# Turning the first layer input raw, with the row scale in the matmul and the gain in the copies

## The chip, the cores and the metric

The kernel runs on the eight cores of one Trainium2 chip, each core on its own 32 of the 256 tokens; every core reads all weights itself and no core talks to another. The metric is the device time in microseconds of the slowest core: 873.33 as the median of three runs (870.73 to 877.61).

Engines in what follows: PE is the matmul engine (TensorE; PEld its weight loads), DVE is VectorE, ACT is ScalarE, POOL is GpSimd, SP is the sync engine, which here only issues DMAs. SPq and ACTq mark DMA issues of those two engines.

## The reference

One decoder layer (DEPTH is 1) on a 256 x 2048 input in f32. Only the first step concerns the change:

```python
def rmsnorm(x, g):
    xf = x.astype(jnp.float32)
    y = xf * lax.rsqrt(jnp.mean(xf * xf, axis=-1, keepdims=True) + RMS_EPS)
    return (y * g.astype(jnp.float32)).astype(x.dtype)
...
        h = rmsnorm(x, g[0])
        proj = h @ w_in[l]
        aq, ak, av, fz, iv, qz, gz = jnp.split(proj, split_idx, axis=-1)
```

After it come dilated attention and a gated recurrence (HGRN2) over the split projections, an output projection, cross-attention into 256 memory tokens, and a SwiGLU feed-forward of width 5632; each sub-layer is normalised before and after and added to the residual.

## The kernel before

**Weights.** All weights are streamed once, in f32, in granules of 128 partitions x 2048 (1 MB each; the last feed-forward step has smaller ones). SP issues one DMA for each granule, in the order in which PE uses them, into a ring of RING = 11 slots (line 309). Before it issues granule n it waits at line 305 until the slot is free (granule n - 11 used by PE, a count of `granule_used`), and at line 307 until granule n - 4 has landed (`on_the_way`, 3 to 5 by the place in the stream). The first eleven granules wait for neither. Three granules of the output projection go to a spare place in `early`, and the two halves of `mem` go to `rows` later. The stream is 285 MB in all.

**Head of the program.** SP issues two DMAs for the two 128-token halves of x (line 283) and goes straight on to the granules. ACT issues six small reads (lines 754 to 759): the norm weight of x as one row, the masks, the relative bias, the one-hot distance table, the other norm weights, and the selection matrix. PE spreads the mask rows (line 409), spreads the norm weight over all partitions by 1-row matmuls into four banks (line 354), and copies this core's own tokens of x for the residual (line 420). ACT squares and sums each half of x (line 740) and gets the reciprocal root (lines 745 and 747). DVE multiplies x in place by the spread norm weight (line 1003); then DVE (line 1008) and ACT (line 774) scale the two halves by the reciprocal root. PE transposes the result by 128x128 blocks in eight groups h0 to h7 of four (line 338), and ACT (line 706) and DVE (line 946) copy them in turn into `h_t`, the transposed h. The scaled rows of x stay in `rows` and are used again by `sum_rows` in the attention stage.

**The heads.** For each of eight heads PE then runs: two or three granules of q (line 360), a granule of the output gate (line 444), a granule of the forget gate (line 460), and a small matmul that spreads one of the other norm weights (line 471). ACT takes the exponential of the forget gate of each head (line 803) and copies the spread weights (line 807). After head 3 DVE adds 1 to four heads' values (line 1027, `forget_sums(0)`), and after head 5 ACT takes their log, which starts DVE's scans (line 1033). Then come the keys and values of both head groups (lines 367, 389, 518), the output projection, cross-attention and feed-forward. The order on each engine is the order of the code; nothing is scheduled by a planner.

## Time and profile before

| | |
|---|---|
| device time, median of three runs | 873.33 us (870.73 to 877.61) |
| span of the profiled execution, slowest core | 859.1 us (cores 854.8 to 859.1) |
| PE busy | 612.0 us, 71% |
| DVE, ACT, POOL busy | 74.0, 66.8, 2.8 us |
| share of the 16 DMA engines, slices 2 to 39 of 40 | 9 tenths or more in each |
| read from HBM | 285.34 MB |

The device time of a run is longer than a span from first to last instruction; of the profiled execution only its span is given, 859.1 us, 14.2 us under the median of the three runs. Times in the trace count from the start of the span. The page's line on the chain of work that ended last shows which resource the end depends on, and the busy shares by slice show where each engine works. In the view of windows, PEclk is the share of full speed that TensorE's clock was granted.

### The profile page before, as it was taken

The numbers are of one execution on the slowest core, as the hardware profiler recorded it, in microseconds if no ns is written. First come the engines' busy times: TensorE is split into PE (matmuls) and PEld (weight loads), VectorE is DVE, ScalarE is ACT, GpSimd is POOL, SyncE is SP. The second block draws the span as 40 slices with busy tenths as digits, with TensorE's granted clock in tenths as the row PEclk, the third lists the DMA queues.
The fourth block names the chain that finished last, engine by engine and source line by source line (L and its number), as shares of the span: only waits on it lengthen the run. The fifth ranks groups of instructions, "written<-read, shape, count | busy, mean of one in ns | idle before, by whom it ended". The sixth has DMA issues, their size and how long they took to land.

```text
span 859.1 us, 8512 instructions; the slowest of 8 cores (854.8 to 859.1 us)
## 1 busy us (share of the span) xinstructions
PE 612.0 (71%) x3727; PEld 233.6 (27%) x3727; DVE 74.0 (9%) x146; ACT 66.8 (8%) x129; POOL 2.8 (0%) x14
## 2 busy tenths in 40 slices
PE   4997898999567665976656666646666655658786
PEld 1664677787011121711001000100000010002342
DVE  2100057122011100100000000000000000000000
ACT  3200032221030100100010000000000000000000
POOL 1000000000000000000000000000000000000000
PEclk9998999999556777875556555565555565557999
DMA  8999999999999999999999999999999999999996
GB/s 273 337 349 344 326 342 340 341 322 334 343 343 332 332 343 345 341 333 335 341 343 343 331 343 340 347 325 345 339 348 330 343 336 340 336 331 341 341 300 239
DMA packets 42101, 286.41 MB, mean 333 GB/s; under 512 B 4742, under 2 KB 6347, under 8 KB 10444
## 3 DMA queue, kind: packets, MB, share of 16 engines
q1 hardware_dynamic: 41378, 285.37, 98.3%
q8 instruction: 29, 0.48, 0.2%
q10 hardware_dynamic: 688, 0.51, 0.2%
q14 instruction: 6, 0.05, 0.0%
HBM read 285.34 MB, written 0.26 MB: 332 GB/s over the span
## 4 chain that ended last, share of the span: by engine, by line
DMA 93%; PE 5%; SPq 1%; issue 0%; ACT 0%; DVE 0%; DVEq 0%
DMA ring<-in_w_gu 23%; DMA ring<-in_w_down 16%; DMA ring<-in_w_gu_last 10%; DMA ring<-in_w_cq 7%; DMA ring<-in_w_cv 6%; DMA ring<-in_w_co 6%; DMA ring<-in_w_ck 6%; DMA ring<-in_w_q 5%; DMA ring<-in_w_f 4%; DMA ring<-in_w_out 4%; DMA ring<-in_w_av 4%; PE bank L460 3%; DMA ring<-in_w_hv 2%; DMA ring<-in_w_k 1%; SPq L309 1%
## 5 line engine op out<-in xcount | busy, mean ns | idle before, releaser
L657 PE MATMUL bank<-ring,early 128*32 128x512 f32 (+1 forms) x768 | 162.5, 941 | 101.5 <-DMA ring<-in_w_gu 71.9
L360 PE MATMUL bank<-ring,early 128*32 128x512 f32 x600 | 119.8, 891 | 63.3 <-DMA ring<-in_w_down 35.5
L657 PEld LDWEIGHTS bank<-ring,early 128*32 128x32 f32 x768 | 19.4, 137 | 241.4 <-DMA ring<-in_w_gu 166.9
L460 PE MATMUL bank<-h_t,ring 128*128 128x256 f32 x256 | 60.0, 395 | 5.4 <-DMA ring<-in_w_f 5.3
L360 PEld LDWEIGHTS bank<-ring,early 128*32 128x32 f32 x600 | 14.7, 130 | 152.6 <-DMA ring<-in_w_down 73.0
L460 PEld LDWEIGHTS bank<-h_t,ring 128*128 128x128 f32 x256 | 49.9, 197 | 15.9 <-DMA ring<-in_w_f 7.3
L389 PE MATMUL bank<-att_t,rows 128*128 128x128 f32 x320 | 38.6, 283 | 1.6 <-DVE att_t L946 0.6
L389 PEld LDWEIGHTS bank<-att_t,rows 128*128 128x128 f32 x320 | 37.9, 199 | 2.4 <-DVE att_t L946 0.8
L367 PE MATMUL bank<-ring,early 128*32 128x512 f32 x128 | 22.9, 797 | 18.3 <-DMA ring<-in_w_ck 17.5
L664 PE MATMUL bank<-ones,consts 128*128 128x256 f32 x132 | 34.4, 396 | 0.0
L664 PEld LDWEIGHTS bank<-ones,consts 128*128 128x128 f32 x132 | 23.3, 189 | 21.4 <-issue 19.1
L360 PE MATMUL bank<-ring,mix_t 128*32 128x512 f32 x104 | 19.9, 872 | 11.4 <-DMA ring<-in_w_out 11.0
L367 PE MATMUL bank<-ring,wide_t 128*32 128x512 f32 x128 | 20.8, 770 | 10.1 <-DMA ring<-in_w_cv 10.1
L931 ACT ACTIVATE early<-bank 128x512 f32<-128x512 f32 (+1 forms) x3 | 1.7, 562 | 302.3 <-PE bank L657 302.3
L1187 DVE TENSOR_TENSOR early<-bank,early 128x512 f32<-128x512 f32 (+1 forms) x3 | 1.9, 647 | 254.0 <-ACT early L931 254.0
L376 PE MATMUL bank<-h_t,wide_t 128*128 128x256 f32 x96 | 22.6, 385 | 0.0
L980 DVE TENSOR_TENSOR early<-bank,gains 128x512 f32<-128x512 f32 x3 | 2.1, 692 | 202.2 <-ACT q_rows L740 202.2
L376 PEld LDWEIGHTS bank<-h_t,wide_t 128*128 128x128 f32 x96 | 17.6, 190 | 5.6 <-issue 3.6
L338 PE MATMUL bank<-consts,rows 128*128 128x128 f32 x64 | 13.0, 361 | 3.7 <-DVE rows L1008 3.1
L354 PE MATMUL bank<-early,ones 1*128 1x512 f32 x16 | 15.3, 1096 | 0.0
L360 PE MATMUL bank<-ring,h_t 128*32 128x512 f32 x128 | 15.1, 597 | 0.0
L740 ACT ACTIVATE q_rows<-bank 128x512 f32<-128x512 f32 (+1 forms) x5 | 2.3, 468 | 154.8 <-PE bank L360 79.2
(146 smaller groups left out, 298.2 us busy)
## 6 DMA issues: line engine op xcount, KB each, us to landing
ring<-in_w_gu SPq DMA_DIRECT2D x64, 1024.0 KB, 12.3
ring<-in_w_down SPq DMA_DIRECT2D x43, 1024.0 KB, 12.1
ring<-in_w_gu_last SPq DMA_DIRECT2D x32, 768.0 KB, 11.8
ring<-in_w_q SPq DMA_DIRECT2D x16, 1024.0 KB, 13.4
ring<-in_w_cq SPq DMA_DIRECT2D x16, 1024.0 KB, 12.6
ring<-in_w_ck SPq DMA_DIRECT2D x16, 1024.0 KB, 12.2
ring<-in_w_cv SPq DMA_DIRECT2D x16, 1024.0 KB, 12.2
ring<-in_w_co SPq DMA_DIRECT2D x16, 1024.0 KB, 12.3
```

The costliest lines, as they stand in the source:

```text
L309: sp.dma_start(ring[:, n % RING, 0:source.shape[-1]], source).then_inc(granule_landed[n % RING], DMA)
L338: mm = nc.tensor.transpose(turned[at][:, n * P:(n + 1) * P], source, ident)
L354: return nc.tensor.matmul(to, ones[0:1, 0:P], rhs, start=start, stop=stop)
L360: mm = nc.tensor.matmul(tile(to, j), operand, w[:, j * NB:(j + 1) * NB], start=first, stop=last)
L367: mm = nc.tensor.matmul(tile(to, j), operand[:, OWN * j:OWN * (j + 1)], w[:, j * NB:(j + 1) * NB], start=first, stop=last)
L376: mm = nc.tensor.matmul(to[:, 0:SEQ], wide_t[:, c, :], h_t[:, c, :], start=c == 0, stop=c == DC - 1)
L389: mm = nc.tensor.matmul(big[n][:, i * P:(i + 1) * P], rows[:, t, c * P:(c + 1) * P], att_t[:, g % 2, t * P:(t + 1) * P], start=t == 0, sto ...
L460: mm = nc.tensor.matmul(big[1 + h % 2][:, 0:SEQ], w[:, c * P:(c + 1) * P], h_t[:, c, :], start=c == 0, stop=c == DC - 1)
L657: mm = nc.tensor.matmul(tile(to[half], k, width), op_t[:, i, OWN * j:OWN * (j + 1)], w[:, k * width:(k + 1) * width], start=c == 0, stop=c ...
L664: nc.tensor.matmul(big[3][:, 0:SEQ], ident, ones[:, :], start=True, stop=True)
L740: nc.scalar.activation(scratch, source, ACT.Square, accum_out=to_col).then_inc(squared, 1)
L980: nc.vector.tensor_tensor(tmp, y, gains[:, k, :], ALU.mult).then_inc(post_scaled, 1)
```

## The change

x lands in its own place in `early` (`x_in`) and stays there. Each half's reciprocal root is computed as soon as that half is squared. DVE multiplies the identity by it (`diag`), and PE multiplies the raw x blocks by that diagonal matrix, which transposes and scales at once; eight banks hold the eight groups. The norm weight is read a second time as 16 rows of 128, transposed to columns (`g_t`), and multiplied in by the copies to `h_t`. Fourteen matmuls on constants (`warm`) run ahead. The spreading of the norm weight over the partitions and the making of the scaled rows move into heads 1 to 4. Five of the small reads go from ACT to SP, between x and the first granule, one of them as two pieces; both reads of x's norm weight are with ACT.

```diff
+        x_in = early[:, 4608:4608 + KT * D].rearrange("p (t n) -> p t n", t=KT)
+        diag = att_t[:, 0, :].rearrange("p (t n) -> p t n", t=KT)
+        g_in = q_rows[0:DC, 0:P]
+        g_row_x = rows[0:1, 0, :]
+        gain_in = early[0:TILES, 2048:2048 + GAIN_HG * NB]
+        hg_in = mix[0:TILES, 0:2, :].rearrange("p g d -> p (g d)")
...
+        h_bank = [*big, *turned, *big[0:2]]
...
             for t in range(KT):
-                sp.dma_start(rows[:, t, :], d["x_rows"][t]).then_inc(x_landed[t], DMA)
+                sp.dma_start(x_in[:, t, :], d["x_rows"][t]).then_inc(x_landed[t], DMA)
+            sp.dma_start(level_mask[0:OWN, :], d["consts"][0:OWN, 3 * P:]).then_inc(mask_rows_landed, DMA)
+            sp.dma_start(rel[0:REL_BUCKETS, :], d["rel_bias"]).then_inc(rel_landed, DMA)
+            sp.dma_start(onehot[:, :], d["onehot"]).then_inc(onehot_landed, DMA)
+            sp.dma_start(gain_in, d["gain_rows"][:, 0:GAIN_HG * NB]).then_inc(gain_landed, DMA)
+            sp.dma_start(hg_in, d["gain_rows"][:, GAIN_HG * NB:]).then_inc(hg_gain_landed, DMA)
+            sp.dma_start(sel[:, :], d["sel"]).then_inc(sel_landed, DMA)
             for g, source in enumerate(stream):
...
+            def warm(n):
+
+                for _ in range(n):
+                    nc.tensor.matmul(turned[0][:, 0:SEQ], ones[:, 0:P], ones[:, :], start=True, stop=True)
+
+            pe.wait_ge(ones_set, 1)
+            warm(WARM[0])
+            pe.wait_ge(ident_made, 1)
+            pe.wait_ge(g_cols_landed, DMA)
+            nc.tensor.transpose(low[:, 0:DC], g_in, ident[0:DC, 0:DC]).then_inc(g_cols_turned, 1)
+            warm(WARM[1])
+            for u in range(KT * BC):
+                t, q = divmod(u, BC)
+                if q == 0:
+                    pe.wait_ge(diag_ready, t + 1)
+                if u >= 6:
+                    pe.wait_ge(h_copied[u % 2], 1)
+                for i in range(BC):
+                    c = BC * q + i
+                    mm = nc.tensor.matmul(h_bank[u][:, i * P:(i + 1) * P], x_in[:, t, c * P:(c + 1) * P], diag[:, t, :],
+                                          start=True, stop=True)
+                mm.then_inc(h_turned, 1)
+
+            pe.wait_ge(g_cols_ready, 1)
+            for j in range(TILES):
+                mm = nc.tensor.matmul(tile(low, j), ident[:, P - OWN:P], x_in[:, 1, j * NB:(j + 1) * NB],
+                                      start=True, stop=True)
+            mm.then_inc(own_turned, 1)
+
             pe.wait_ge(same_made, TILES)
             pe.wait_ge(mask_rows_landed, DMA)
...
                 mm.then_inc(granule_used, 1)
 
-            pe.wait_ge(x_gained, KT * BC)
+            for parity in range(2):
+                pe.wait_ge(h_copied[parity], BC)
             for h in range(HEADS):
                 w = granule(G_F[h])
                 if h >= 2:
                     pe.wait_ge(fz_exp, h - 1)
                 for c in range(DC):
-                    if h == 0 and c % 2 == 0:
@@ -468,9 +484,27 @@
                         pe.wait_ge(own_ready, 1)
                     else:
                         pe.wait_ge(gain_copied, h)
-                    nc.tensor.matmul(low[:, 0:GAIN_W[h]], sel[:, :], gain_in[:, h * NB:h * NB + GAIN_W[h]],
-                                     start=True, stop=True).then_inc(gain_spread, 1)
+                        if h == GAIN_HG:
+                            pe.wait_ge(hg_gain_landed, DMA)
+                    row = hg_in if h == GAIN_HG else gain_in[:, h * NB:(h + 1) * NB]
+                    nc.tensor.matmul(low[:, 0:GAIN_W[h]], sel[:, :], row, start=True, stop=True).then_inc(gain_spread, 1)
+                if h == 0:
+
+                    pe.wait_ge(rel_landed, DMA)
+                    pe.wait_ge(onehot_landed, DMA)
+                    pe.wait_ge(rel_one_set, 1)
+                    pe.wait_ge(masks_copied, 1)
+                    nc.tensor.matmul(mid[0:HEADS, 0:DISTANCES], rel[:, :], onehot[:, :], start=True, stop=True).then_inc(beta_done, 1)
+                if 1 <= h <= BC:
+
+                    if h == 1:
+                        pe.wait_ge(beta_copied, 1)
+                        pe.wait_ge(g_x_landed, DMA)
+                    else:
+                        pe.wait_ge(x_rows_ready, KT * (h - 1))
+                    spread(mid[:, :], g_row_x[:, (h - 1) * NB:h * NB]).then_inc(g_x_spread, 1)
                 if h == 6:
+                    pe.wait_ge(x_rows_ready, KT * BC)
                     pe.wait_ge(q_rows_ready, 1)
...
@@ -751,31 +785,27 @@
                 act.wait_ge(summed, sum_count(name))
                 rstd(name, D, mid[:, 0:1], norm_col[name])
 
+            act.dma_start(g_in, d["g_x"].rearrange("o (c p) -> (o c) p", p=P)).then_inc(g_cols_landed, DMA)
             act.dma_start(g_row_x, d["g_x"]).then_inc(g_x_landed, DMA)
-            act.dma_start(level_mask[0:OWN, :], d["consts"][0:OWN, 3 * P:]).then_inc(mask_rows_landed, DMA)
-            act.dma_start(rel[0:REL_BUCKETS, :], d["rel_bias"]).then_inc(rel_landed, DMA)
-            act.dma_start(onehot[:, :], d["onehot"]).then_inc(onehot_landed, DMA)
-            act.dma_start(gain_in, d["gain_rows"]).then_inc(gain_landed, DMA)
-            act.dma_start(sel[:, :], d["sel"]).then_inc(sel_landed, DMA)
             nc.scalar.preload_act_table_set("natural_log_exp_and_others")
 
             act.wait_ge(ones_set, 1)
             for t, scratch in ((0, wide[:, :]), (1, wide_t[:, :, :].rearrange("p c n -> p (c n)"))):
                 act.wait_ge(x_landed[t], DMA)
-                square(f"x{t}", rows[:, t, :], sq_x[:, t:t + 1], scratch)
-            act.wait_ge(squared, square_count("x1"))
+                square(f"x{t}", x_in[:, t, :], sq_x[:, t:t + 1], scratch)
+                act.wait_ge(squared, square_count(f"x{t}"))
+                rstd(f"x{t}", D, sq_x[:, t:t + 1], rstd_x[:, t:t + 1])
             act.dma_start(key_mask[:, :], d["key_mask"]).then_inc(mask_landed, DMA)
-            rstd("x", D, sq_x, rstd_x)
-
-            act.wait_ge(normed, norm_count("x"))
-            for n in range(BC):
-                part = rows[:, 1, n * NB:(n + 1) * NB]
-                act.wait_ge(x_gained, BC + n + 1)
-                nc.scalar.activation(part, part, ACT.Copy, scale=rstd_x[:, 1:2]).then_inc(x_rows_ready[1], 1)
-            for u in range(8):
-                copy_turn(f"h{u}", h_t[:, 2 * u:2 * u + 2, :].rearrange("p c s -> p (c s)"))
-            act.wait_ge(beta_done, 1)
-            nc.scalar.activation(beta[:, :], mid[0:HEADS, 0:DISTANCES], ACT.Copy).then_inc(beta_copied, 1)
+
+            act.wait_ge(g_cols_ready, 1)
+            for u in range(0, KT * BC, 2):
+                t, q = divmod(u, BC)
...
+
+            def x_diag(t):
+
+                dve.wait_ge(ident_made, 1)
+                dve.wait_ge(normed, norm_count(f"x{t}"))
+                nc.vector.tensor_scalar(diag[:, t, :], ident, rstd_x[:, t:t + 1], None, ALU.mult).then_inc(diag_ready, 1)
+
+            x_diag(0)
+            dve.wait_ge(g_cols_ready, 1)
+            for u in range(1, KT * BC, 2):
+                t, q = divmod(u, BC)
+                dve.wait_ge(h_turned, u + 1)
+                nc.vector.tensor_tensor(h_t[:, BC * q:BC * (q + 1), t * P:(t + 1) * P],
+                                        h_bank[u][:, :].rearrange("p (c s) -> p c s", c=BC),
+                                        g_t[:, BC * q:BC * (q + 1)].unsqueeze(2).to_broadcast((P, BC, P)),
+                                        ALU.mult).then_inc(h_copied[1], 1)
+                if u == 1:
+                    x_diag(1)
             dve.wait_ge(masks_spread, 1)
             nc.vector.tensor_copy(level_mask, mid[:, 0:(LEVELS + 1) * OWN]).then_inc(masks_copied, 1)
-            for t in range(KT):
-                dve.wait_ge(squared, square_count(f"x{t}"))
-                if t == 1:
-                    dve.wait_ge(own_turned, 1)
-                for n in range(BC):
-                    part = rows[:, t, n * NB:(n + 1) * NB]
-                    if t == 0:
-                        dve.wait_ge(g_x_spread, n + 1)
-                    nc.vector.tensor_tensor(part, part, big[n][:, :], ALU.mult).then_inc(x_gained, 1)
-            dve.wait_ge(normed, norm_count("x"))
+
             for n in range(BC):
-                part = rows[:, 0, n * NB:(n + 1) * NB]
-                dve.wait_ge(x_gained, n + 1)
-                nc.vector.tensor_scalar(part, part, rstd_x[:, 0:1], None, ALU.mult).then_inc(x_rows_ready[0], 1)
-            for u in range(8):
-                copy_turn(f"h{u}", h_t[:, 2 * u:2 * u + 2, :].rearrange("p c s -> p (c s)"))
+                part = slice(n * NB, (n + 1) * NB)
+                dve.wait_ge(g_x_spread, n + 1)
+                for t in range(KT):
+                    nc.vector.scalar_tensor_tensor(rows[:, t, part], x_in[:, t, part], rstd_x[:, t:t + 1], mid[:, :],
+                                                   ALU.mult, ALU.mult).then_inc(x_rows_ready, 1)
 
```

On POOL the identity matrix is made ahead of the four steps of `same` instead of behind them, and in ACT's head loop the copy of `beta` stands behind the first head's weights instead of ahead of the loop.

Where the instructions stand. SP at the start of the program, before (`ring<-in_w_...` are granules):

```order
L283 DMA rows<-in_x_rows 128x2048 x2
L309 DMA ring<-in_w_q 128x2048 x2
L309 DMA ring<-in_w_gz 128x2048
L309 DMA ring<-in_w_f 128x2048
L309 DMA ring<-in_w_q 128x2048 x3
```

SP at the same place, in the changed kernel:

```order
L291 DMA early<-in_x_rows 128x2048 x2
L292 DMA consts<-in_consts 32x192
L293 DMA rel<-in_rel_bias 32x8
L294 DMA onehot<-in_onehot 33x288
L295 DMA early<-in_gain_rows 4x2560
L296 DMA mix<-in_gain_rows 4x256
L297 DMA sel<-in_sel 4x128
L323 DMA ring<-in_w_q 128x2048 x2
L323 DMA ring<-in_w_gz 128x2048
```

Six issues now stand between x and the first granule; the order of the granules is as it was.

PE from its first matmul to the second head, before (L354 spreads x's norm weight, L338 transposes, L434 is the distance table, L360, L444 and L460 are the first head's projections, L471 the spread of another norm weight):

```order
L409 MATMUL bank<-consts 128x192
L354 MATMUL bank<-early,ones 128x512 x4
L420 MATMUL bank<-rows,consts 32x512 x4
L338 MATMUL bank<-consts,rows 128x128 x32
L434 MATMUL bank<-onehot,rel 8x288
L360 MATMUL bank<-ring,h_t 32x512 x8
L444 MATMUL bank<-ring,h_t 32x256 x8
L460 MATMUL bank<-h_t,ring 128x256 x16
L471 MATMUL bank<-early,sel 128x512
L360 MATMUL bank<-ring,h_t 32x512 x12
```

PE at the same place, in the changed kernel:

```order
L430 MATMUL bank<-consts,q_rows 128x16
L424 MATMUL bank<-ones 128x256 x8
L440 MATMUL bank<-att_t,early 128x128 x32
L446 MATMUL bank<-early,consts 32x512 x4
L452 MATMUL bank<-consts 128x192
L374 MATMUL bank<-ring,h_t 32x512 x8
L462 MATMUL bank<-ring,h_t 32x256 x8
L476 MATMUL bank<-h_t,ring 128x256 x16
L490 MATMUL bank<-early,sel 128x512
L497 MATMUL bank<-onehot,rel 8x288
L374 MATMUL bank<-ring,h_t 32x512 x12
```

The four spreads are gone from the start, the own tokens' copies and the mask rows stand behind the 32 block multiplies, and the distance table stands inside the first head. PE in the changed kernel from the fourth head's end (the spread of x's weight is L368):

```order
L476 MATMUL bank<-h_t,ring 128x256 x16
L490 MATMUL bank<-early,sel 128x512
L368 MATMUL bank<-rows,ones 128x512
L374 MATMUL bank<-ring,h_t 32x512 x8
L462 MATMUL bank<-ring,h_t 32x256 x8
L476 MATMUL bank<-h_t,ring 128x256 x16
L490 MATMUL bank<-mix,sel 128x256
```

Such a spread stands in four heads, each behind the small matmul that was there; the heads' own projections keep their order.

## Rows read from the trace of the kernel before

**Rows 1.** The page: the chain that ended last by engine, and the DMA queues.

```profile
DMA 93%; PE 5%; SPq 1%; issue 0%; ACT 0%; DVE 0%; DVEq 0%
...
q1 hardware_dynamic: 41378, 285.37, 98.3%
...
q10 hardware_dynamic: 688, 0.51, 0.2%
```

**Rows 2.** Busy time by stretch: length, engines, PEclk, DMA share, GB/s.

```profile
0.00:20.00 20.00, 9.67 (x18) 3.33 (x18) 5.25 (x9) 7.15 (x10) 2.75 (x14) 1.00 0.88 276
1.00:2.00 1.00, 0.00 (x0) 0.00 (x0) 0.00 (x0) 0.00 (x0) 0.77 (x3) 1.00 0.28 33
30.00:100.00 70.00, 62.12 (x389) 39.31 (x382) 0.69 (x1) 4.92 (x10) 0.00 (x0) 0.98 1.01 342
100.00:175.00 75.00, 71.77 (x728) 56.07 (x731) 30.69 (x74) 18.67 (x34) 0.00 (x0) 0.98 1.00 340
175.00:850.00 675.00, 461.15 (x2535) 131.49 (x2525) 31.24 (x52) 30.55 (x64) 0.00 (x0) 0.65 1.00 337
```

**Rows 3.** SP's waits: total us, times, longest (slowest core, core 3).

```profile
SPq L307 <- DMA ring<-in_w_gz: 37.8, 7, 22.7
...
SPq L309 <- PE bank L444: 0.7, 2, 0.4
...
SPq L309 <- PE bank L518: 0.2, 1, 0.2
```

**Rows 4.** The same view of core 0.

```profile
SPq L309 <- PE bank L518: 2.3, 2, 1.9
```

**Rows 5.** SP in order of time: start, length, engine, line, transfer, count.

```profile
0.74 0.87 SPq L283 DMA_DIRECT2D rows<-in_x_rows  x2
1.66 1.11 SPq L309 DMA_DIRECT2D ring<-in_w_q  x2
...
8.87 29.33 SPq L309 DMA_DIRECT2D ring<-in_w_q  x3
40.31 0.33 SPq L309 DMA_DIRECT2D ring<-in_w_gz  x1
```

**Rows 6.** ACT in order of time, its first 14 us.

```profile
1.29 0.34 ACTq L755 DMA_DIRECT2D consts<-in_consts  x1
...
2.87 0.40 ACTq L758 DMA_DIRECT2D early<-in_gain_rows  x1
3.30 0.50 ACTq L759 DMA_DIRECT2D sel<-in_sel  x1
...
11.02 1.91 ACT L740 ACTIVATE wide_t<-rows 128x2048 f32<-128x2048 f32 x1 [2.22 <-DMA rows<-in_x_rows]
```

**Rows 7.** DMA issues: transfer, size, us from issue to landing.

```profile
ring<-in_w_gu SPq DMA_DIRECT2D x64, 1024.0 KB, 12.2
...
out<-res SPq DMA_DIRECT2D x1, 128.0 KB, 2.0
```

**Rows 8.** PE in order of time, the start.

```profile
8.83 7.03 PE L354 MATMUL bank<-early,ones 1*128 1x512 f32 x8
...
20.80 6.55 PE L338 MATMUL bank<-consts,rows 128*128 128x128 f32 x28 [3.07 <-DVE rows L1008]
...
28.70 1.92 PE L360 MATMUL bank<-ring,h_t 128*32 128x512 f32 x16
```

**Rows 9.** PE in order of time, heads 3 to 6.

```profile
67.78 1.07 PE L444 MATMUL bank<-ring,h_t 128*32 128x256 f32 x16 [1.76 <-DMA ring<-in_w_gz]
70.90 8.86 PE L460 MATMUL bank<-h_t,ring 128*128 128x256 f32 x32 [2.05 <-DMA ring<-in_w_f]
...
86.21 7.17 PE L460 MATMUL bank<-h_t,ring 128*128 128x256 f32 x32 [1.82 <-DMA ring<-in_w_f]
...
99.30 7.17 PE L460 MATMUL bank<-h_t,ring 128*128 128x256 f32 x32 [2.12 <-DMA ring<-in_w_f]
...
116.43 1.12 PE L354 MATMUL bank<-wide,ones 1*128 1x512 f32 x2
```

**Rows 10.** DVE in order of time, from 60 us.

```profile
80.22 0.69 DVE L1027 TENSOR_SCALAR early<-early 128x1024 f32<-128x1024 f32 x1 [51.29 <-ACT early L803]
108.98 0.62 DVE L1033 TENSOR_TENSOR_SCAN early<-ones,early 128x224 f32<-128x224 f32 x1 [28.07 <-ACT early L786]
```

**Rows 11.** The chain that ended last, in order of time: start, length.

```profile
172.15 1.81 PE bank L518 x61
173.95 13.73 DMA ring<-in_w_av
```

54 lines of the change are left out of this document (22 added, 32 removed).

## The prediction

> **What bounds the kernel now.** I read first the chain of work that ended last. DMA holds 93% of it and PE 5% [rows 1]. Next I read the windows, to see whether the DMA engines really never pause. From 30 to 850 us their share is 1.00 or 1.01 at 337 to 342 GB/s, both where PE is nearly full (71.77 of 75 us between 100 and 175) and where it is not [rows 2]. The page confirms it by volume: 285.37 MB in SP's queue, 98.3% of the engines' span [rows 1]. So the time is the start of the stream, its bytes at about 340 GB/s, and a short tail. Only a change in one of these three moves the end: the stream starts earlier or later, it gets a hole, or its bytes change.
>
> The head of the program is the place to look for slack, since PE's first projection starts only at 28.70 [rows 8]. The question is whether the stream waits for that start. It could: granule 11 needs the slot of granule 0. But SP's waits show that what ended last there was the landing of an earlier granule, with 22.7 us as the longest wait of this kind [rows 3], and the three issues that start at 8.87 end at 38.20 [rows 5]. By then PE had been using granules for nine microseconds. All of SP's waits for PE that I list come to 0.9 us on this core, and 2.3 us behind L518 on core 0 [rows 3, 4]. An issue that waits is no hole in the stream: a granule lands 12.2 us after its issue [rows 7] with four under way, about 3.05 us each, so three others still keep the engines busy for about 9.2 us.
>
> PE does hold the chain at one place: its group at L518 ends at 173.95 and releases the next issue [rows 11]. It is reached by an unbroken run of PE work that starts at 99.30, where PE had waited 2.12 us for a granule [rows 9]. That run is the only place where PE could hurt the stream, and 9.2 us of cover stand behind it.
>
> **The change, part by part.**
>
> *Shorter path to the first projection.* The eight DVE multiplies by the spread weight, the eight scalings and the 1-row spreads leave the path. What remains behind the landing of the second half of x is one square of 1.91 us from 11.02 [rows 6], the root, 16 block multiplies (28 such blocks took 6.55 us, so 3.7 us [rows 8]), and the own-token and mask matmuls, for which I take 3 us with the small steps. That puts the first projection at about 20 us, 8 to 9 us earlier; the bounds are 16.7 (only square and multiplies) and 28.70 (nothing gained). Worth to the end: 0, since the stream does not wait for it. PE catches up with the stream in an earlier head and then waits there for granules as it does at 67.78 and 70.90 [rows 9].
>
> *Work moved into heads 1 to 4.* Four spreads on PE. The same shape took 1.12 us in mid-kernel [rows 9] and 7.03/4 = 1.76 us at the start [rows 8], so 4.5 to 7.0 us in all. In heads 3 to 5 PE waits about 2 us in each before the forget gate's granule [rows 9], and heads 0 to 2 now start 8 us sooner, so each spread fits in idle time. The last one that matters stands ahead of 99.30: 2.12 us of waiting less 1.12 leaves 1.0, so the unbroken run starts when it did. If that were missed, its 1.12 us meets the 9.2 us in flight. The warm-up matmuls and the distance table are earlier and covered alike. Cost 0.
>
> *DVE and ACT.* The eight products of x by the root and the weight now stand ahead of `forget_sums(0)`. The last two wait for head 4's spread, at 86.21 + 7.17 + 1.12 + 1.12 = 95.6, so with two operations of at most 1.1 us the sum starts near 98 instead of 80.22 and ends by 99; what uses it on DVE starts at 108.98, released by ACT's log [rows 9, 10]. The log sits behind the sixth head's forget gate, whose group ends at 99.30 + 7.17 = 106.5. Cover left: about 7 us. Cost 0.
>
> *Small reads on SP's queue.* This is the one part that touches the stream. ACT's issues of the five reads run from 1.29 to 3.80, 2.51 us, and the split piece adds another like the 0.40 of its parent [rows 6]: 2.9 us. SP's first granule issue moves from 1.66 [rows 5] to about 4.6. The engines start to move x between 1 and 2 us (share 0.28, 33 GB/s [rows 2]), and x is 2.10 MB, 6.2 us at 340 GB/s, so they are busy with it until about 8. A granule issued at 4.6 reaches them about a microsecond later (x: issued 0.74, moving before 2), near 5.7. That leaves 2.3 us of cover: no hole, cost 0. Without the cover it costs the whole 2.9 us. The other bound: by 20 us the engines moved 276 GB/s x 20 us = 5.52 MB, where 340 GB/s from 1.7 us on would have been 6.22 MB [rows 2]; the 0.70 MB are 2.1 us, the most that any better start of the stream can give back. I take 0, nearest to the row of the full stretch, and keep -2.1 and +2.9. In a sentence of its own, the Trainium skill, page "DMA: Bandwidth & Descriptors", section "Issuing engines are not separate DMA queues", says that transfers started by different engines run on the same 16 DMA engines and that starting them from several engines saves only issue time; by that rule the move gives back none of the small reads' transfer time and only adds SP's issue time, which is a loss of 2.9 us or nothing as the cover goes.
>
> *The second read of x's weight* adds 16 short packets. All 688 packets of ACT's queue take 0.2% of 859.1 us, 1.7 us [rows 1], so 16 take 0.04 us. The total bytes are otherwise the same.
>
> **Sum.** 859.1 + 0.0 = 859.1 us of span. What lies around the span is not shown for this execution; the median of the three runs is 14.2 above it and I carry that over unchanged: **873.3 us**. With the bounds of -2.1 and +2.9 on the start and the spread of the three runs (870.73 to 877.61) the forecast's own range is 868.6 to 880.5; the extremes seldom meet, so 868 to 880.
>
> **Rivals.**
>
> *A. The stream does wait for PE's start.* If the 22.7 us wait were PE's and not a landing's, the stream would move up by as much as PE, 8 to 9 us, to 864.5 or so, and 862 if the start's 2.1 us came too. Against it: the wait is put down to a landing, and the share stays at 1.00 behind it [rows 2, 3]. Chance 0.04, half of it beyond 1%.
>
> *B. The small reads are passed one by one at the head of SP's queue.* The lone 128 KB store took 2.0 us from issue to landing [rows 7]. Six transfers that each hold the queue that long are 12.0 us behind x, during which the granules stand still: 885.3. It decides as soon as more than 2.3 us of it is not covered by x, and shows in the first-granule landing. Against it: granules of the same queue, one behind the other, land about 3.05 us apart with the engines at 1.00, so a transfer's latency does not block the next. Of such reads the Trainium skill, page "DMA: Bandwidth & Descriptors", section "Rules for kernel authors", says that under 64 KB a transfer is mostly overhead; all six are smaller, and only this rival takes that overhead as time in which the engines stand still. Chance 0.04.
>
> *C. PE falls behind in the run from 99.30 to 173.95.* With longer waits in the first heads the granted clock may be low when that run starts; after the waits of 1.76 and 2.05 us one forget-gate group took 8.86 us instead of 7.17 [rows 9]. At half speed the three groups of heads 5 to 7 would take 3 x 7.17 = 21.5 us more; less the 9.2 us in flight, 12.3 us of hole: 885.6. It decides only from 9.2 us of lateness on. Against it: the one case in this trace cost 1.7 us. Chance 0.03.
>
> *D. The path to the first projection is not shorter*, because PE's queue now waits for something late (the columns of the weight, or a copy). PE would start near 28.7 with the spreads on top; the stream does not feel it: 873.3. Chance 0.06.
>
> **How the numbers follow.** Forecast 0.80; A 0.04, B 0.04, C 0.03, D 0.06 at the forecast's time; 0.03 for something that no row shows, split between both sides. The two runs furthest apart among the three differ by 0.8%, so about 1% (8.7 us, 864.6 and 882.1) is what a measurement can tell from no change. Faster by more: half of A, some of the unexplained and a rest of the forecast, 0.04. Slower by more: B, C with a little unexplained, less where they come out smaller, 0.06. Within: 0.90. The range of 868 to 880 leaves out most of A, B and C and a tail of the forecast, under 2 in 10.
>
> **What would show it.** First projection on PE near 20 us, and PE waits for granules in heads 0 to 2 that were not there before. DMA share 0.97 to 1.02 in every stretch from 10 us on; in the first 20 us within 0.7 MB of 5.52. SP's three issues before the pause end again near 38 us, released by a landing. The forget gate of head 5 starts within 3 us of 99.30, and the chain is again over 90% DMA. The prediction is wrong if the first granules land later by more than 3 us, if a window after 20 us shows a share under 0.95, or if the stretch from 30 us to the last granule has another length than now.

## The result and the profile after

The changed kernel took 877.21 us (median of 20 runs, 872.86 to 881.25), the kernel before 872.57 us (20 runs beside them, 865.01 to 877.61). The ratio is 1.0054 with an interval of 1.0037 to 1.0072: it is slower by about half a per cent, 4.6 us by the medians. The ratios of this document leave out executions in which a whole die was slow, so they can differ a little from the ratio of the medians. The forecast was 873.3 us and no cost.

The profiled execution has 877.34 us of device time and a longest span of 875.5 us; two others give 872.86 beside 871.1 and 879.03 beside 877.3. So 1.8 us lie around a span, and not the 14.2 that the forecast carried over. If the same 1.8 us lie around the spans of the kernel before, its usual longest span is about 871 us. Its profile, with all eight spans between 854.8 and 859.1, thus belonged to an execution some 12 us shorter than the usual one. What its usual executions look like core by core is not on record for this chip; the list of the cores of the changed kernel shows it for that one (span, mean granted clock):

```profile
core 0: 875.3 us, clock 0.691
core 1: 871.3 us, clock 0.698
core 2: 874.1 us, clock 0.687
core 3: 875.5 us, clock 0.693
core 4: 862.8 us, clock 0.718
core 5: 859.3 us, clock 0.713
core 6: 869.6 us, clock 0.693
core 7: 873.5 us, clock 0.693
```

All cores do the same work. Two take about 860 us, six about 10 to 16 us more, and the late ones have the lower clock. Cores are late mostly in neighbouring pairs, 0 and 1, 2 and 3 and so on. The page of the slowest, core 3, with its chain, SP's queue, and the granted clock and DMA share in 40 slices:

```profile
DMA 77%; PE 19%; SPq 2%; DVE 1%; issue 1%; ACT 0%; DVEq 0%
...
q1 hardware_dynamic: 41542, 285.48, 97.3%
...
PEclk9988788888876586795556555555555555556999
DMA  8999999797999999999999999999999999999996
```

DMA holds 77% of the chain instead of 93%, PE 19% instead of 5% [rows 1]. The two 7s in the row of DMA are holes in the stream; the bytes are as before. The windows place them (start and end, length, engines, PEclk, DMA share, GB/s). Core 3, 875.5 us:

```profile
0.00:20.00 20.00, 18.12 (x101) 14.66 (x101) 3.42 (x7) 10.63 (x25) 2.75 (x14) 1.00 0.88 257
...
100.00:150.00 50.00, 48.21 (x290) 32.61 (x289) 22.37 (x55) 12.99 (x20) 0.00 (x0) 0.81 1.00 338
150.00:170.00 20.00, 20.00 (x261) 16.69 (x259) 6.84 (x17) 2.52 (x4) 0.00 (x0) 0.81 0.78 251
170.00:205.00 35.00, 34.17 (x293) 27.40 (x293) 5.94 (x11) 6.40 (x19) 0.00 (x0) 0.81 1.00 326
205.00:225.00 20.00, 20.00 (x246) 19.55 (x245) 5.62 (x11) 3.63 (x8) 0.00 (x0) 0.81 0.78 248
```

Core 5 of the same execution, 859.3 us:

```profile
150.00:170.00 20.00, 18.27 (x224) 12.20 (x222) 3.30 (x7) 2.70 (x8) 0.00 (x0) 1.00 1.00 335
170.00:205.00 35.00, 34.56 (x468) 32.65 (x467) 9.33 (x17) 7.33 (x19) 0.00 (x0) 1.00 1.00 335
205.00:225.00 20.00, 14.37 (x216) 7.65 (x215) 1.27 (x3) 1.49 (x4) 0.00 (x0) 0.93 1.00 333
```

At a granted clock of 0.81 PE is full for 20 of 20 us in both late stretches and the DMA share falls to 0.78; at 1.00 PE has idle time in all three and the share stays at 1.00. In the two stretches core 3 moves (335 - 251) x 20 + (333 - 248) x 20 = 3.4 MB less than core 5, which is 10 us at 337 GB/s, out of the 16.2 between the two cores. The other 6 us are a slightly lower rate in the stretches where the share is at 1.00 or PE plays no part (257 against 268 GB/s in the first 20 us, 335 against 337 from 400 to 850 us); PE does not explain these. SP says who held the granules back (total, times, longest):

```profile
SPq L323 <- PE bank L552: 27.0, 8, 8.7
```

The row of before that answers to it is 0.2 us [rows 3]. The heads 3 to 6 of the changed kernel, where the forecast saw PE wait 2 us each for a granule [rows 9]:

```profile
73.79 8.69 PE L476 MATMUL bank<-h_t,ring 128*128 128x256 f32 x32 [1.33 <-DMA ring<-in_w_f]
82.41 1.34 PE L490 MATMUL bank<-early,sel 4*128 4x512 f32 x2
83.58 1.22 PE L368 MATMUL bank<-rows,ones 1*128 1x512 f32 x2
84.73 4.58 PE L374 MATMUL bank<-ring,h_t 128*32 128x512 f32 x24
...
90.38 8.69 PE L476 MATMUL bank<-h_t,ring 128*128 128x256 f32 x32
...
100.17 1.22 PE L368 MATMUL bank<-rows,ones 1*128 1x512 f32 x2
...
104.60 8.69 PE L476 MATMUL bank<-h_t,ring 128*128 128x256 f32 x32
```

A forget-gate group takes 8.69 us instead of 7.17, the last wait for a granule is the 1.33 us ahead of 73.79, and both later spreads (L368) stand in unbroken PE work. The unbroken run starts at 73.79, not 99.30. Where it starts depends on when the clock falls: on core 0, as late at 875.3 us, PE still waits 1.94 us ahead of head 4's forget gate and is without waits only from 106.61 on.

### The profile page after: what moved, and what is told of

Read it like the earlier page. It is cut to its first block, busy times and chain, and to the rows that moved or that the text cites. A ratio compares the mean times of both kernels' runs of the same rounds, so it can differ in the third digit from the quotient of the medians.

```text
span 875.5 us, 8620 instructions; the slowest of 8 cores (859.3 to 875.5 us)
## 1 busy us (share of the span) xinstructions
PE 642.8 (73%) x3788; PEld 260.8 (30%) x3788; DVE 73.5 (8%) x145; ACT 66.8 (8%) x139; POOL 2.8 (0%) x14
## 4 chain that ended last, share of the span: by engine, by line
DMA 77%; PE 19%; SPq 2%; DVE 1%; issue 1%; ACT 0%; DVEq 0%
DMA ring<-in_w_gu 23%; DMA ring<-in_w_down 15%; DMA ring<-in_w_gu_last 10%; DMA ring<-in_w_cq 6%; DMA ring<-in_w_ck 6%; DMA ring<-in_w_co 6%; DMA ring<-in_w_q 5%; PE bank L476 5%; PE bank L403 4%; DMA ring<-in_w_out 3%; PE bank L390 3%; PE bank L381 2%; PE bank L552 1%; DMA ring<-in_w_cv 1%; DMA ring<-in_w_f 1%; PE bank L374 1%
## 5 line engine op out<-in xcount | busy, mean ns | idle before, releaser
L691 PE MATMUL bank<-ring,early 128*32 128x512 f32 (+1 forms) x768 | 165.4, 957 | 98.7 <-DMA ring<-in_w_gu 71.9
L691 PEld LDWEIGHTS bank<-ring,early 128*32 128x32 f32 x768 | 19.6, 139 | 242.2 <-DMA ring<-in_w_gu 168.0
L476 PE MATMUL bank<-h_t,ring 128*128 128x256 f32 x256 | 68.1, 433 | 7.0 <-DMA ring<-in_w_f 7.0
L476 PEld LDWEIGHTS bank<-h_t,ring 128*128 128x128 f32 x256 | 55.2, 219 | 20.2 <-DMA ring<-in_w_f 9.5
L374 PEld LDWEIGHTS bank<-ring,early 128*32 128x32 f32 x600 | 14.5, 129 | 153.5 <-DMA ring<-in_w_down 70.9
L403 PE MATMUL bank<-att_t,rows 128*128 128x128 f32 x320 | 44.1, 309 | 1.1 <-DVE att_t L978 0.6
L403 PEld LDWEIGHTS bank<-att_t,rows 128*128 128x128 f32 x320 | 43.4, 224 | 1.9 <-DVE att_t L978 0.8
L390 PE MATMUL bank<-h_t,wide_t 128*128 128x256 f32 x96 | 25.7, 423 | 0.0
L374 PE MATMUL bank<-ring,mix_t 128*32 128x512 f32 x104 | 14.3, 676 | 7.6 <-DMA ring<-in_w_out 7.6
L374 PE MATMUL bank<-ring,h_t 128*32 128x512 f32 x128 | 17.2, 671 | 0.0
L381 PEld LDWEIGHTS bank<-ring,early 128*32 128x32 f32 x128 | 3.0, 122 | 33.2 <-DMA ring<-in_w_ck 31.3
L1052 DVE SCALAR_TENSOR_TENSOR rows<-early,stat,bank 128x512 f32<-128x512 f32 x8 | 5.6, 745 | 76.1 <-PE bank L368 76.1
## 6 DMA issues: line engine op xcount, KB each, us to landing
ring<-in_w_gu SPq DMA_DIRECT2D x64, 1024.0 KB, 12.3
```

The costliest lines, as they stand in the source:

```text
L374: mm = nc.tensor.matmul(tile(to, j), operand, w[:, j * NB:(j + 1) * NB], start=first, stop=last)
L381: mm = nc.tensor.matmul(tile(to, j), operand[:, OWN * j:OWN * (j + 1)], w[:, j * NB:(j + 1) * NB], start=first, stop=last)
L390: mm = nc.tensor.matmul(to[:, 0:SEQ], wide_t[:, c, :], h_t[:, c, :], start=c == 0, stop=c == DC - 1)
L403: mm = nc.tensor.matmul(big[n][:, i * P:(i + 1) * P], rows[:, t, c * P:(c + 1) * P], att_t[:, g % 2, t * P:(t + 1) * P], start=t == 0, sto ...
L476: mm = nc.tensor.matmul(big[1 + h % 2][:, 0:SEQ], w[:, c * P:(c + 1) * P], h_t[:, c, :], start=c == 0, stop=c == DC - 1)
L691: mm = nc.tensor.matmul(tile(to[half], k, width), op_t[:, i, OWN * j:OWN * (j + 1)], w[:, k * width:(k + 1) * width], start=c == 0, stop=c ...
```

## The experiments

Three theories.

- **T1, lateness.** On a core whose clock is granted at 0.81, PE is the bound from the head on in which the clock falls (from 74 us on core 3). Work added to heads 3 and 4 then delays everything up to 220 us, and the stream stands once the granules in flight are used up. On a core at full clock the change costs nothing.
- **T2, trigger.** The warm-up matmuls and the denser start make the chip grant the low clock more often, and that is what costs.
- **T3, start.** The six small reads ahead of the granules, or the early traffic, start the stream later.

All four groups below ran on four other chips, where the low clock comes much less often than in the first measurement; of the kernel before 89 of 680 pairs of cores were late there. So beside the ratio I use the spans of late pairs: cores 0 and 1, 2 and 3, 4 and 5, 6 and 7 form pairs, and a pair is late when its slower core is over 5 us above the median core at full clock on that chip (853.7, 857.3, 853.8 and 853.7 us in the order of the groups). Pairs of one execution are not independent of each other, so few pairs say little.

### First group: does the change cost anything, and at its start?

`e0_before` is the kernel before, once more. `e1_reads_on_act` is the changed kernel with the six reads back on ACT's queue:

```diff
-            sp.dma_start(level_mask[0:OWN, :], d["consts"][0:OWN, 3 * P:]) ...
-            sp.dma_start(rel[0:REL_BUCKETS, :], d["rel_bias"]) ...
...
             act.dma_start(g_row_x, d["g_x"]).then_inc(g_x_landed, DMA)
+            act.dma_start(level_mask[0:OWN, :], d["consts"][0:OWN, 3 * P:]) ...
+            act.dma_start(rel[0:REL_BUCKETS, :], d["rel_bias"]) ...
...
```

`e2_narrow_spreads` spreads 8 columns of the weight instead of 512 in heads 2 to 4 (it leaves out the weight of three quarters of the columns). `e3_no_warm` drops the 14 warm-up matmuls:

```diff
-WARM = (6, 8)
+WARM = (0, 0)
```

> The kernel before, unchanged, to see its typical execution by core. The changed kernel's profile shows six of eight cores with a granted clock of 0.81 from about 80 to 230 us and spans of 870 to 875, and two cores without it at 859 to 863; the profile of before that the prediction used has no core with it. Theory 1 (lateness): cores with the 0.81 stretch exist in most executions of before too, the slowest core is one of them, near 870 us of span and 872.6 of device time, and the change only makes such a core later. Theory 2 (trigger): before has no such stretch in most executions, all cores lie near 857 to 860, and the change brings it. Ratio 1.000 within 0.003 either way.

> The changed kernel with the six small reads back on ACT's queue. Theory 3 (start of the stream): the granules start 3 to 4 us sooner after the program's start, the first 20 us carry 0.3 to 0.4 MB more, and the kernel gets 1 to 3 us faster, 874 to 876. Theory 1: the start is worth about 1 us at most, since on the slow cores PE is the bound from 74 us on; 876 to 877. Theory 2: no change, 877.

> The changed kernel with three of the four spreads of x's norm weight in the heads cut from 512 to 8 columns; so three quarters of the weight are left out of the scaled rows of x, which the attention stage sums. Takes about 1.0 us of PE off each of heads 2, 3 and 4. Theory 1: those of heads 3 and 4, where PE no longer waits on a slow core, come off the end, 2 to 3 us, 874 to 875.5. Theories 2 and 3: no more than 0.5 us, 877.

> The changed kernel without the fourteen matmuls on constants at its start. Theory 2, if the early load brings the 0.81 stretch: fewer cores show it, mean clocks near 0.71, 873 or less. Theories 1 and 3: 877 within 1; the projections start 1 to 3 us later for the slower block multiplies, which PE's waits in heads 0 to 2 take up.

Measured beside 857.37 us of before: 857.66 (ratio 0.9988, 0.9949 to 1.0027), 857.78 (0.9984, 0.9957 to 1.0011), 857.36 (0.9985, 0.9952 to 1.0018), 856.71 (0.9985, 0.9955 to 1.0015). Nothing differs. The reads on ACT's queue bring SP's first granule issue back to where it was, from 5.31 us in the changed kernel:

```profile
0.74 0.87 SPq L291 DMA_DIRECT2D early<-in_x_rows  x2
1.66 1.71 SPq L317 DMA_DIRECT2D ring<-in_w_q  x2
```

and the time does not follow, which is against T3: 3.6 us on that queue are worth less than the measurement tells. The 872 to 877 us that the expectations named did not come: these executions hardly had the low clock, so for T1 and T2 the group only says that the change is free without it.

### Second group: the price of spreads on a late core

`f0_after` is the changed kernel. `f1_three_spreads` issues each of the four spreads three times:

```diff
+                    spread(mid[:, :], g_row_x[:, (h - 1) * NB:h * NB])
+                    spread(mid[:, :], g_row_x[:, (h - 1) * NB:h * NB])
                     spread(mid[:, :], g_row_x[:, (h - 1) * NB:h * NB]).then_inc(g_x_spread, 1)
```

`f2_spreads_early` puts the spreads of both weights into heads 0 to 2, where PE still waits for granules, the core of the edit being

```diff
-                if 1 <= h <= BC:
...
+                for n in ((0,), (1, 2), (3,))[h] if h < 3 else ():
```

and `f3_before_spreads` is the kernel before with four spreads that nothing uses in heads 1 to 4:

```diff
+                if 1 <= h <= BC:
+                    if h == 1:
+                        pe.wait_ge(beta_copied, 1)
+                    spread(mid[:, :], rows[0:1, 1, (h - 1) * NB:h * NB])
```

> The changed kernel, unchanged, beside the kernel before on the same chip, by core. In the first four runs the chip ran nearly all cores at full clock and no variant differed; there the cores of before that had the low clock (mean 0.69 to 0.70) ended at 860 to 864, all others near 853, and the one low pair of the variant with full spreads at 867 to 868. Theory 1 (lateness): on cores at full clock this kernel equals before within 1 us; on cores with the 0.81 stretch it is 4 to 6 us later than before's such cores. Theory 2 (trigger): the same lateness on such cores, but clearly more of them than in before. Theory 3 (start of the stream): 1 to 3 us later on all cores.

> The changed kernel with each of the four spreads in heads 1 to 4 done three times into the same bank, 2 x 1.05 us more of PE in each. Theory 1: on cores with the 0.81 stretch, where PE no longer waits from head 3 on, 4 to 6 us later than the changed kernel; at full clock 0 to 1 us. Theories 2 and 3: nothing on either kind of core beyond 1 us.

> The changed kernel with the four spreads of x's weight in heads 0 to 2 and the six spreads of the other norm weights two by two in heads 0 to 2, so that heads 3 to 5 lose 2 x 1.05 + 2 x 1.26 + 0.74 = 5.4 us of PE (durations at 0.81 from the changed kernel's trace). Theory 1: cores with the 0.81 stretch end about 5 us earlier than the changed kernel's, near before's or a little below; at full clock no change. Theories 2 and 3: no change on either.

> The kernel before with four extra 1-row spreads behind the small matmul of heads 1 to 4, of no use to the output, nothing else changed. Theory 1: on cores with the 0.81 stretch 2 to 4.5 us later than before, at full clock 0: the spreads alone make most of the change's loss. Theories 2 and 3: equal to before on both kinds of core.

Measured beside 866.03 us of before: 861.9 (0.9999, 0.9957 to 1.0041), 862.19 (0.9976, 0.9947 to 1.0006), 862.32 (0.9998, 0.9962 to 1.0034) and, for the kernel before with the four spreads alone, 873.39 (1.005, 1.0002 to 1.0098). The last is the one of the four that had late pairs about as often as before did, 17 of its 48 against 35 of 140, and it repeats the loss of the change (1.0054) without its early start, its reads or its warm-up. The lateness of late pairs on this chip: before 7.4 us, changed 12.4 (five pairs), four useless spreads 14.3, three spreads each 22.6 (three pairs only). The useless spreads thus cost 6.9 us on such a pair and the tripled ones 10.2 us, both more than expected (2 to 4.5 and 4 to 6). The three late pairs of `f2_spreads_early` are 6.3, 11.5 and 13.0 us late, which does not tell whether they come back to before's 7.4.

The trace of `f1_three_spreads` has a late core 0 (878.2 us), and there PE reaches the forget gate of head 5 at 112.70 us; on a late core of the changed kernel that was 106.12 (`f0_after`, below). Both are at head 3's gate at about 74 us, so the four further spreads in heads 1 and 2 have cost next to nothing, and the four in heads 3 and 4 cost 6.3 us, 1.6 us each (the two heads take 19.64 and 18.76 us against 16.59 and 15.50).

The trace of `f0_after` has two late cores, 4 and 5, with the clock granted at 0.81 for most of the first 190 us. Its core 5, 869.7 us:

```profile
74.03 8.69 PE L476 MATMUL bank<-h_t,ring 128*128 128x256 f32 x32
82.65 1.33 PE L490 MATMUL bank<-early,sel 4*128 4x512 f32 x2
83.81 1.22 PE L368 MATMUL bank<-rows,ones 1*128 1x512 f32 x2
84.96 4.67 PE L374 MATMUL bank<-ring,h_t 128*32 128x512 f32 x24
...
90.62 8.69 PE L476 MATMUL bank<-h_t,ring 128*128 128x256 f32 x32
```

The same place of the kernel before on a core with the same course of the clock, core 5 of `h0_before` (863.4 us; it comes with the fourth group):

```profile
73.94 8.69 PE L460 MATMUL bank<-h_t,ring 128*128 128x256 f32 x32
82.57 1.33 PE L471 MATMUL bank<-early,sel 4*128 4x512 f32 x2
83.83 3.36 PE L360 MATMUL bank<-ring,h_t 128*32 128x512 f32 x24
87.00 1.24 PE L444 MATMUL bank<-ring,h_t 128*32 128x256 f32 x16
88.17 8.69 PE L460 MATMUL bank<-h_t,ring 128*128 128x256 f32 x32
```

Both reach the forget gate of head 3 at 74.0 us. The changed kernel was still 4.6 us ahead at head 1's gate (40.89 against 45.49) and 2.3 at head 2's (57.44 against 59.72); the spreads of heads 1 and 2 took the rest. Without them it would not have been much earlier either, since on core 3 of the changed kernel's profile head 3's granule came only at 73.79. From there the head takes 90.62 - 74.03 = 16.59 us against 14.23, so 2.4 us more, of which 1.15 is the spread. The rest is the projection behind it, 4.67 us for the same 24 matmuls that take 3.36 in the kernel before. The windows show why (PEclk is the third number from the end). `f0_after`, core 5, then `h0_before`, core 5:

```profile
84.00:86.00 2.00, 2.00 (x10) 0.34 (x13) 0.93 (x2) 0.60 (x1) 0.00 (x0) 0.76 1.03 324
86.00:88.00 2.00, 2.00 (x16) 0.46 (x12) 0.48 (x1) 0.00 (x0) 0.00 (x0) 0.50 0.98 320
88.00:90.00 2.00, 2.00 (x24) 0.68 (x20) 0.00 (x0) 0.00 (x0) 0.00 (x0) 0.64 0.99 340
```

```profile
86.00:88.00 2.00, 2.00 (x28) 0.67 (x20) 0.00 (x0) 0.00 (x0) 0.00 (x0) 0.81 1.05 328
```

Behind the 4-row and the 1-row matmuls the grant falls to 0.50, the 1.2 GHz level, for two to four microseconds, though PE was never idle. It does not do so behind each: on core 4 of the same execution it stays at 0.81 there and the 24 matmuls take 3.36 us, and behind the same spread on the full-clock core 5 of the changed kernel's profile they take 2.78 us, as without one. Head 4 repeats it: its next forget gate starts at 106.12 against 101.35, so the core is 4.8 us behind with two spreads (core 4 of both traces: 104.81 against 101.12, 3.7 us), and heads 5 to 7 carry that on unchanged (116.67 against 111.90, 129.33 against 124.56). In the changed kernel's own profile the dip came behind the spread of head 3 only (4.58 us for the 24 matmuls at 84.73), and there it is 3.3 us behind at 104.60. Not all of it reaches the end: by the spans it is 12 us above its chip's full-clock cores where `h0_before` is 9 to 10 above its own.

### Third group: how much lateness is absorbed, and do the warm-up matmuls trigger it?

`g0_before` and `g1_after` repeat the two kernels. `g2_early_no_warm` is the version that these reasons would build: spreads early as in `f2`, no warm-up, the reads on ACT's queue. `g3_before_late` is the kernel before with 24 useless spreads in heads 5 to 7:

```diff
+                if h >= 5:
...
+                    for _ in range(8):
+                        spread((mid if h < 7 else turned[1])[:, :], rows[0:1, 1, 0:NB])
```

> The kernel before again, for a trace of a core with the low clock; none of its traces so far has one (on the second chip 34 of 140 pairs of cores had it in the unprofiled runs, ending at 864.7 where the others ended at 857.5). If the trace has such a core, theory 1 (lateness) expects PE without waits for granules from about 74 to 220 us, the share of the DMA engines below 0.95 somewhere between 150 and 230, and SP waiting 10 us or more for PE at the values' matmuls; theory 3 expects full DMA there and a later start. Ratio 1.000 within 0.003.

> The changed kernel again, for more cores of both kinds beside before on one chip. Theory 1: full-clock cores equal to before within 1 us, low-clock cores 4 to 6 us later (869.7 against 864.7 on the second chip); the ratio is 1.000 where low clocks are rare and 1.005 where nearly every execution has one. Theory 2 (trigger): clearly more low-clock pairs than in before; on the second chip it was 5 of 48 against 34 of 140, which speaks against it.

> The version that should beat both: the changed kernel with all spreads in heads 0 to 2, without the warm-up matmuls, and with the small reads back on ACT. Theory 1: at full clock equal to before within 1 us; low-clock cores 3 to 6 us earlier than the changed kernel's and 0 to 3 us earlier than before's, so ratio 0.996 to 1.000. Theory 3: 1 to 3 us earlier on all cores. Theory 2: fewer low pairs than the changed kernel.

> The kernel before with 24 useless 1-row spreads in heads 5 to 7, 24 x 1.05 = 25 us of PE in the stretch in which PE has no slack, on every core, at whatever clock. It measures at full clock how much lateness of PE the stream absorbs: theory 1 expects 25 us less the 9.2 us in flight, about 16 us later on full-clock cores (873 against 857), with DMA share well below 1.00 between 110 and 230 us; low-clock cores later by the whole 25 to 30 us. Theory 3: the stream is not touched by PE, 0 to 2 us.

Measured beside 857.27 us of before: 856.89 (0.9996, 0.9967 to 1.0025), 856.75 (0.9967, 0.9931 to 1.0003), 856.78 (1.0005, 0.9968 to 1.0041) and 900.49 (1.045, 1.0386 to 1.0515).

`g3` cost more than expected, again through the dips. Its core 5, 876.8 us, has a clock near full apart from them; here PE in the first eight spreads, then two of its windows:

```profile
105.76 9.38 PE L354 MATMUL bank<-rows,ones 1*128 1x512 f32 x16
```

```profile
110.00:115.00 5.00, 5.00 (x7) 1.51 (x5) 3.69 (x16) 0.00 (x0) 0.00 (x0) 0.53 0.99 360
...
135.00:157.00 22.00, 22.00 (x74) 11.69 (x75) 4.46 (x6) 4.11 (x6) 0.00 (x0) 0.81 0.30 109
```

At 181.1 us, where the values' first group starts, it is 32.8 us behind the same core of `g0_before` (148.3), and its span is 23.0 us above 853.8. So 9.8 us were absorbed, near the prediction's figure for the three granules in flight, 9.2 us. The five other cores of this execution that had a clock of 0.97 to 1.00 from 190 to 230 us are 38.8 to 48.6 us behind there and end 30.8 to 45.2 us above 853.8, so with them only 3.4 to 8.0 us were absorbed. A few microseconds of lateness are free, then, and nearly all beyond them is paid. A core at 0.81 has spent this cover already.

That the warm-up brings the low clock is not borne out: `g2` has three late pairs of 48, as `g1` has on the same chip, and one of them gives a trace (core 7, 864.1 us) where the clock is low from 100 us on without any warm-up matmul. The lateness of the three is 9.2 to 10.3 us, against 13.9 to 18.0 for the three of the changed kernel and a median of 9.3 for before on this chip.

### Fourth group: the same, with late cores in the kernel before

`h0_before`, `h1_after`, `h2_spreads_early` (as `f2`) and `h3_narrow_spreads` (as `e2`).

> The kernel before once more, for a trace of one of its cores with the low clock, which is still missing. Theory 1 (lateness): such a core shows a granted clock of 0.81 over most of 100 to 220 us, the DMA share under 0.95 in one of the stretches after 150, SP waiting over 10 us for PE at the values' matmuls (L518), and ends about 9 us behind the others. Without such a core in the trace the question stays open.

> The changed kernel beside it. Theory 1: its low-clock pairs end 4 to 6 us later than before's (so far 869.7 against 864.7 on the second chip, 869.6 against 863.1 on the third), its full-clock cores within 1 us. Theory 2 (trigger): more low-clock pairs than before.

> The changed kernel with all ten spreads in heads 0 to 2, for more of its low-clock pairs (7 on the second chip so far). Theory 1: they end 4 to 7 us before the changed kernel's and within 2 us of before's; at full clock no difference. Theory 2: no difference to the changed kernel.

> The changed kernel with three of its four spreads of x's weight cut to 8 columns (that part of the weight is left out of the scaled rows), only one low-clock pair of it is known, at 864.1 on the first chip where the one full variant ended at 868.1. Theory 1: low-clock pairs 2 to 4 us before the changed kernel's. Theories 2 and 3: the same as the changed kernel.

Measured beside 863.9 us of before: 861.07 (0.9979, 0.9937 to 1.0022), 857.44 (0.9957, 0.992 to 0.9995), 856.89 (0.9964, 0.9929 to 0.9998), 857.2 (0.9953, 0.9911 to 0.9995). Here the changed kernels are faster by 0.4%. The kernel before had late pairs more often, 31 of 188 against 6 of 144 for the three changed ones, which would account for it. Its traced execution is such a one, with only cores 4 and 5 late, and on core 5 PE waits for no granule in the eight heads:

```profile
core 3: 854.8 us, clock 0.713
core 4: 859.8 us, clock 0.703
core 5: 863.4 us, clock 0.700
core 6: 855.5 us, clock 0.723
```

On that core SP's waits for the values' group (L518) come to

```profile
SPq L309 <- PE bank L518: 22.7, 6, 9.5
```

where the undisturbed core of the kernel before had 0.2 [rows 3]. So a core at 0.81 loses time in the same way in the kernel before; the change adds to it.

**Late pairs over all four groups** (pairs late, of how many; median lateness of a late pair):

| kernel | late pairs | lateness, us |
|---|---|---|
| before | 89 of 680 | 8.6 (half of them 7.3 to 10.4) |
| changed | 11 of 144 | 13.9 (half of them 11.3 to 15.8) |
| before, 4 spreads in heads 1 to 4 | 17 of 48 | 14.3 |
| changed, each spread three times | 3 of 48 | 22.6 |
| changed, spreads in heads 0 to 2 | 5 of 96 | 5.6, 6.3, 11.5, 13.0, 16.3 |
| the same, no warm-up, reads on ACT | 3 of 48 | 9.2, 9.9, 10.3 |
| changed, spreads of 8 columns | 2 of 96 | 10.4, 10.8 |
| changed, no warm-up | 1 of 48 | 8.7 |
| changed, reads on ACT | 1 of 48 | 14.4 |

`g3_before_late`, in which every pair is late, is left out of the table. A late pair of the changed kernel is 5.3 us later than one of before. That is near the 4.6 us of the first measurement, where in all 20 executions of the changed kernel the longest span was 871 us or more.

**T1 holds.** Spreads added to the kernel before make its late pairs 6.9 us later on the same chip, and more of them in the changed kernel make it worse (22.6), while at full clock nothing changes. The opposite direction points the same way but is not shown: the eight late pairs with an early place for the spreads have a median of 10.1 us and the two with 8 columns 10.6, against 13.9.

**T2 is not seen** on these chips: all forms of the changed kernel together have 26 late pairs of 528, 5%, against 13% for the kernel before. **T3 falls**: at full clock all forms lie within about 1 us of before, and the reads' queue makes no difference.

## Why the prediction was wrong

- **The reading that failed first: one execution was taken as typical.** The sum carried 14.2 us "around the span" from the difference between the profile and the median. Those are 1.8 us around the span, as every run with spans on record has within 0.7 us, and about 12 us by which the usual execution is longer. That these are late cores is inferred from the changed kernel's spans and from `h0_before`; the spans of before's own usual executions on that chip are not on record. The warning was in numbers already shown: a device time 14 us above a span of 859.1, with nothing in the trace that could fill it. All later steps were then made for a granted clock of 0.98 to 1.00 up to 175 us [rows 2].
- **The term that was mis-sized: "work moved into heads 1 to 4 ... cost 0".** It was costed against 2 us of waiting in each of heads 3 to 5 [rows 9]. At 0.81 a forget-gate group takes 8.69 us instead of 7.17 and these waits are gone. The spreads of heads 3 and 4 then cost up to 2.4 us each, 1.15 of it the spread and 1.2 the dip of the clock that often follows: 3.7 and 4.8 us on PE on the two late cores of `f0_after` instead of 0, 5.3 on the spans of late pairs, 4.6 in the time. Even at full clock the 1.0 us of waiting that should have been left ahead of head 5's gate was not there on core 5 of the changed kernel's profile, where that gate starts at 101.56 without a wait; there the cover took it.
- **The fallback "1.12 us meets the 9.2 us in flight" failed for the same reason.** The cover exists, though at 3.4 to 9.8 us it was smaller on most cores than the 9.2 named, and on a late core it is spent before the change adds anything: `h0_before` has a DMA share of 0.87 between 140 and 180 us, `f0_after` 0.80.
- **Rival C had the place and the wrong form.** It saw PE falling behind in the run up to 173.95 as soon as the granted clock is low, and that is what decides. It took the 1.2 GHz level in three groups and 12.3 us from it, as an event that the change might cause, with a chance of 0.03. What the runs show is a long stretch at 0.81, with or without the change, on which the change adds about 5 us.
- **Right: the shorter path.** PE's first projection starts at 20.62, forecast about 20, and the gain is worth nothing, since the waits return in heads 0 to 2 (1.80, 2.02 and 1.87 us ahead of the forget gates). This holds at 0.81 too, where PE is at the same place at 74 us in both kernels. Rivals A and D are out.
- **Right: DVE and ACT.** On core 3 the sum that was forecast to end by 99 us ends at 103.44, and what uses it starts at 115.92, still released by ACT's log.
- **Right: the small reads.** The first granule is issued at 5.31 (forecast 4.6), the three issues before the pause end at 39.47 (forecast 38), the first 20 us moved 257 x 20 = 5.14 MB on core 3, 0.38 less than before and inside the 0.7 allowed. Rival B is out by `e1`.
- **Wrong by the prediction's own signs**: a DMA share of 0.78 between 150 and 170 us, under the 0.95 that it named, and a chain with 77% DMA instead of over 90%.

The Trainium skill, page "TensorE: Matmul & The Clock Gate", section "Part 1: The HAM clock gate (the "warmup" mystery)", describes a peak-current limit that takes a whole die of four cores to 13/16 of the clock, 81.2%, once a third core of that die runs dense matmuls. The rows agree with the level, 0.81, and with its coming on several cores at once; they differ in who gets it, since cores 4 and 5 alone had it in `h0_before` and `f0_after` while cores 6 and 7 of their die did not, and it came in some executions of a kernel and not in others.

**Open.** What makes a pair of cores get 0.81; why the executions of the first measurement had it so much oftener than the other chips, where 13% of the pairs of before were late; whether the changed kernel really gets it less often there, and if so why, as its denser start would suggest the opposite. For the chip of the first measurement the spans of before's cores are not on record, so it stays untested whether the change also made more of its cores late; that part of T2 is open there, and the cause of the 4.6 us is carried over from the other chips. No version beat both kernels: with the spreads early the ratio is 0.9998 (0.9962 to 1.0034), with no warm-up as well 1.0005 (0.9968 to 1.0041), and the 0.9964 (0.9929 to 0.9998) of the fourth group is not below the changed kernel's 0.9957. There the kernel before, run again beside itself, came out at 0.9979. Whether an early place for the spreads would win back the loss where the low clock is the rule was not measured, since those executions did not come on these four chips.

## What to carry to other kernels

Before a profile is taken as the kernel, set its device time beside the median and look at the span and clock of every core; where, as here, a span lies 1.8 us under its own device time, a gap of 14 us says that the profiled execution was not the usual one. Price the slack of an engine at the lowest clock that its executions show, not at that of one good profile: 2 us of waiting per head were gone at 0.81. Work that is moved off a start path is better placed where the engine still waits for the stream at that clock, here heads 0 to 2; that this wins the time back was not measured.

## What the runs showed of the hardware

- The granted clock of TensorE has a level at 0.81 that lasted 100 to 190 us, mostly by pairs of cores, and made identical cores of one execution 16 us apart (859.3 and 875.5).
- A 4-row and a 1-row matmul behind each other were often, not always, followed by a dip to 0.50 while PE stayed fully busy: 24 projections took 4.67 us instead of 3.36. In `g3_before_late` the clock was at 0.53 from 110 to 115 us, in the second half of 16 one-row matmuls in a row.
- Six small reads ahead of a stream of 1 MB granules in the same queue cost nothing that 0.3% would show (857.37 for before, 857.78 with them elsewhere; with them in place 857.36 and 856.71, in versions that differ in one more thing each).
- A stream with four granules under way absorbed 3.4 to 9.8 us of lateness of its consumer, by core, where the lateness was 33 to 49 us.
